# DeltaNet's triangular inverses: blocks of 16 by back substitution on VectorE, TensorE keeps the levels 16, 32 and 64

### What is the reference?

```python
def gated_delta_rule_chunked(q, k, v, g, beta):
    G = jnp.cumsum(g, axis=-1)
    ...
    decay = jnp.exp(jnp.where(lower_incl, G[..., :, None] - G[..., None, :], -jnp.inf))
    kb = k * beta[..., None]
    a_mat = jnp.where(lower_strict, jnp.einsum('bhnid,bhnjd->bhnij', kb, k) * decay, 0.0)
    rhs = jnp.concatenate([v * beta[..., None], kb * jnp.exp(G)[..., None]], axis=-1)
    sol = lax.linalg.triangular_solve(a_mat + jnp.eye(C, dtype=f32), rhs, left_side=True, lower=True)
    u, w = sol[..., :dv], sol[..., dv:]
    qk = jnp.einsum('bhnid,bhnjd->bhnij', q, k) * decay
    ...
```

### Which lines change?

`LEVELS` goes from 7 to 4: the masks of levels 1, 2, 4 and 8 are no longer used on PE; what remains are the levels of block size 16, 32 and 64 (masks `up` from the fifth on, `down` cut to three). The inverses of the diagonal blocks of 16 come from DVE, for all 12 pairs of tile and head of one direction at once, in arrays of 128 partitions x 12 x 16: `dve_dn_decays` (the decays within blocks, by a 32x32 block transpose), `dve_dn_diagonal` (the diagonal blocks of k·k), `dve_dn_blocks` (their product) and 15 steps `dve_dn_substitute` for each direction, each of them a `stream_shuffle` that spreads one row of every block, a product and a difference, with a drain behind each.

A prologue `DN_PRE` of eight visits with two fill steps each does the transposes of k and q and the products k·k and q·k for both tiles. Behind it lies a gap of 16 fill steps, in which DVE does direction 0; direction 1 is done one step behind each of the visits 3 to 17 of the plan (run 0 has visits 0 to 19). `DN_FILL` is 72, so 16 + 16 + 72 fill steps take the place of 104. In the plan v = 0 is now G and E, v = 1 has only DVE work (AT, the spread of the blocks into U, the mask, the transpose to T), v = 2 to 7 are the three levels, v = 8 to 10 the end. `na_norm_due` starts the norms at visits 2, 9, 16, 23 and 76.

```diff
-    ("incl_f", 128), ("incl_b", 128), ("up", 7 * 128), ("down", 7 * 128), ("eye", 128),
+    ("incl_f", 128), ("incl_b", 128), ("up", 7 * 128), ("down", 3 * 128), ("eye", 128), ("blocks", 128),
+    ("tri", 2 * 16), ("eye16", 16),
 ])
+BLOCK = 16
...
+    mask("blocks", r // BLOCK == c // BLOCK)
+    inner = np.arange(BLOCK)[None, :]
+    mask("tri", np.stack([inner > r % BLOCK, inner < r % BLOCK], axis=1))
+    mask("eye16", inner == r % BLOCK)
...
-DN_FILL = 104
+DN_FILL = 72
...
-LEVELS = 7
-DN_UW = 4 + 2 * (LEVELS - 1)
+LEVELS = 4
+DN_UW = 2 + 2 * (LEVELS - 1)
 DN_VISITS = DN_UW + 3
+DN_PRE = [(t, s, b) for t in range(TILES) for s in range(2) for b in range(2)]
+DN_PRE_FILL, DN_GAP = 2, 16
 
...
-    return n >= 2 and v == 0 or n % 2 == 0 and v == DN_UW + 1
+    return n % 2 == 0 and v == DN_UW + 1
...
-DN_WEIGHT = {1: 3, 2: 4, 3: 4}
+DN_WEIGHT = {0: 3, 1: 5, 2: 3}
...
+def pe_dn_pre(k, pe, t, s, b):
...
+    if s == 0:
+        if t == 0:
+            pe.wait_ge(k.dn_tok, b + 1)
+        else:
+            pe.wait_ge(k.dn_kept, b + 1)
+        for h in range(3):
+            pe.transpose(X[:, h, :], k.dn_p[:, 6 + h0 + h, t, :], k.ident)
+            mm = pe.transpose(Y[:, h, :], k.dn_p[:, h0 + h, t, :], k.ident)
+        mm.then_inc(k.dn_tr, 1)
+    else:
+        pe.wait_ge(k.dn_trs, i + 1)
+        for h in range(3):
+            pe.matmul(Y[:, h, :], m.kT[:, h, :], m.kT[:, h, :], start=True, stop=True)
+            mm = pe.matmul(X[:, h, :], m.kT[:, h, :], k.dn_p[:, h0 + h, t, :], start=True, stop=True)
+        mm.then_inc(k.dn_qk, 1)
...
+def act_dn_pre(k, act, t, s, b):
...
+    if s == 0:
+        act.wait_ge(k.dn_tr, i + 1)
+        act.activation(m.kT[:, :, :], X, ACT.Copy)
+        act.activation(k.dn_p[:, h0:h0 + 3, t, :], Y, ACT.Copy).then_inc(k.dn_trs, 1)
+    else:
+        act.wait_ge(k.dn_qk, i + 1)
+        act.activation(k.dn_kk_kept[b][t], Y, ACT.Copy)
+        act.activation(k.dn_qk_kept[b][t], X, ACT.Copy).then_inc(k.dn_kept, 1)
...
+def dve_dn_decays(k, dve, d):
+    G = dn_tokens_of(k.s_G[:, :, 0, :], d)
+    turned, e = k.dn_turned[d], k.dn_N16[:, d, :, :]
+    dve.tensor_copy(turned[:, :, :].rearrange("p (t h) c -> p t h c", t=TILES),
+                    G.unsqueeze(3).broadcast_to([128, TILES, DN_H, 32]))
+    dve.drain()
+    dve.transpose(turned[:, :, :].rearrange("p i c -> p (i c)"), turned[:, :, :].rearrange("p i c -> p (i c)"))
+    dve.drain()
+    halves = k.cs("halves")
+    dve.tensor_scalar(e, turned[:, :, 0:16], halves[:, 0:1], None, ALU.mult)
+    dve.drain()
+    dve.scalar_tensor_tensor(e, turned[:, :, 16:32], halves[:, 1:2], e, ALU.mult, ALU.add)
+    dve.drain()
+    e4 = e.rearrange("p (t h) j -> p t h j", t=TILES)
+    dve.tensor_tensor(e4, e4, G.unsqueeze(3).broadcast_to([128, TILES, DN_H, BLOCK]), ALU.subtract)
+    dve.drain()
+    dve.tensor_scalar(e, e, 0.0, None, ALU.min).then_inc(k.dn_near, 1)
+def act_dn_decays(k, act, d):
+    act.wait_ge(k.dn_near, d + 1)
+    act.activation(k.dn_N16[:, d, :, :], k.dn_N16[:, d, :, :], ACT.Exp).then_inc(k.dn_near_exp, 1)
+def dve_dn_diagonal(k, dve, t, b):
+    dve.wait_ge(k.dn_kept, 2 * t + b + 1)
+    dve.drain()
+    dve.tensor_tensor(k.dn_masked[:, :, :], k.dn_kk_kept[b][t], spread_rows(k.ms("blocks"), 3), ALU.mult)
+    dve.drain()
+    dve.tensor_reduce(k.dn_kk16[:, t, 3 * b:3 * b + 3, :],
+                      k.dn_masked[:, :, :].rearrange("p h (n j) -> p h j n", j=BLOCK), AX, ALU.add)
+def dve_dn_blocks(k, dve, d):
+    N = k.dn_N16[:, d, :, :]
+    N4 = N.rearrange("p (t h) j -> p t h j", t=TILES)
+    dve.wait_ge(k.dn_near_exp, d + 1)
+    dve.drain()
+    dve.tensor_tensor(N4, N4, k.dn_kk16[:, :, :, :], ALU.mult)
+    dve.drain()
+    beta = dn_tokens_of(k.s_beta, d).unsqueeze(3).broadcast_to([128, TILES, DN_H, BLOCK])
+    dve.tensor_tensor(N4, N4, beta, ALU.mult)
+    dve.drain()
+    tri = k.ms("tri")[:, BLOCK * d:BLOCK * d + BLOCK]
+    dve.tensor_tensor(N, N, spread_rows(tri, TILES * DN_H), ALU.mult)
+    dve.tensor_copy(k.dn_U16[d][:, :, :], spread_rows(k.ms("eye16"), TILES * DN_H))
+    dve.drain()
+def dve_dn_substitute(k, dve, d, n):
+    c = BLOCK - 1 - n if d == 0 else n
+    w = slice(c, BLOCK) if d == 0 else slice(0, c + 1)
+    N, U, row, step = k.dn_N16[:, d, :, :], k.dn_U16[d], k.dn_row[d], k.dn_step[d]
+    dve.stream_shuffle(row[:, :, w], U[:, :, w], [BLOCK * (p // BLOCK) + c for p in range(32)])
+    dve.drain()
+    dve.tensor_tensor(step[:, :, w], row[:, :, w], N[:, :, c:c + 1].broadcast_to([128, TILES * DN_H, w.stop - w.start]),
+                      ALU.mult)
+    dve.drain()
+    dve.tensor_tensor(U[:, :, w], U[:, :, w], step[:, :, w], ALU.subtract)
+    dve.drain()
...
-    elif v == 3:
-        pe.wait_ge(k.dn_am, LEVELS * 2 * n + b + 1)
-        if n < 2:
-            pe.wait_ge(k.dn_kept, 4 * n + b + 1)
-        for h in range(3):
-            mm = pe.transpose(Y[:, h, :], m.Am[:, h, :], k.ident)
-        mm.then_inc(k.dn_z, 1)
+    elif v == 1:
+        pass
...
+        at = DN_H * t + h0
+        near = k.dn_U16[d][:, at:at + 3, :].unsqueeze(2).broadcast_to([128, 3, 128 // BLOCK, BLOCK])
+        same = k.ms("blocks").rearrange("p (n j) -> p n j", j=BLOCK).unsqueeze(1)\
+                .broadcast_to([128, 3, 128 // BLOCK, BLOCK])
+        dve.tensor_tensor(m.U[:, :, :].rearrange("p h (n j) -> p h n j", j=BLOCK), near, same, ALU.mult)
         dve.drain()
-        am(0).then_inc(k.dn_am, 1)
-        dve.drain()
-        dve.tensor_tensor(m.U[:, :, :], spread_rows(k.ms("eye"), 3), m.Am[:, :, :], ALU.subtract)
-        dve.drain()
-    elif v == 3:
-        dve.wait_ge(k.dn_z, LEVELS * 2 * n + b + 1)
-        dve.tensor_tensor(m.T[:, :, :], spread_rows(k.ms("eye"), 3), Y, ALU.subtract)
-        am(1).then_inc(k.dn_am, 1)
-    elif 4 <= v < DN_UW:
-        level = (v - 4) // 2 + 1
+        am(1)
+        dve.transpose(m.T[:, :, :].rearrange("p h d -> p (h d)"), m.U[:, :, :].rearrange("p h d -> p (h d)"))\
+           .then_inc(k.dn_am, 1)
...
-    end = 4 * (na_norm_chunk(k, c).q0 + 4) - k.dn_start
-    return min(next(i for i in range(len(DN_PLAN)) if dn_at(i + 1) >= end) + 3, len(DN_PLAN) - 8)
+    end = 4 * (na_norm_chunk(k, c).q0 + 4) - k.dn_start - DN_PRE_FILL * len(DN_PRE) - DN_GAP
+    due = next(i for i in range(len(DN_PLAN)) if dn_at(i + 1) >= end) + 3
+    return min(max(due, 2 + 7 * c), len(DN_PLAN) - 8)
...
     pe_fill(k, pe, 7)
+    for t, s, b in DN_PRE:
+        pe_fill(k, pe, DN_PRE_FILL)
+        pe_dn_pre(k, pe, t, s, b)
+    pe_fill(k, pe, DN_GAP)
...
+    for i, (t, s, b) in enumerate(DN_PRE):
+        act_fill(k, act, DN_PRE_FILL)
+        act_dn_pre(k, act, t, s, b)
+        if i < 2:
+            act_dn_decays(k, act, i)
+        if i == 5:
+            act.wait_ge(k.okv_saved, 16)
+    act_fill(k, act, DN_GAP)
...
     qk_gain(k, dve, 29, "na_q", "na_k")
+    for i, (t, s, b) in enumerate(DN_PRE):
+        dve_fill(k, dve, DN_PRE_FILL)
+        if i < 2:
+            dve_dn_decays(k, dve, i)
+        if s == 1:
+            dve_dn_diagonal(k, dve, t, b)
+    dve_dn_blocks(k, dve, 0)
+    for n in range(BLOCK - 1):
+        if n % 4 == 0:
+            dve_fill(k, dve, DN_GAP // 4)
+        dve_dn_substitute(k, dve, 0, n)
     for i, (n, b, v) in enumerate(DN_PLAN):
-        late = dn_quota(i) if 1 <= v <= 3 else 0
+        late = dn_quota(i) if v <= 1 else 0
         dve_fill(k, dve, dn_quota(i) - late)
         dve_na_norm(k, dve, i)
         dve_dn_visit(k, dve, n, b, v)
         dve_fill(k, dve, late)
+        if i == 2:
+            dve_dn_blocks(k, dve, 1)
+        elif 2 < i < 2 + BLOCK:
+            dve_dn_substitute(k, dve, 1, i - 3)
```

More of the change, by code:

```diff
@@ L109, in shape_constants @@
     put("causal", np.where(r >= c, 0.0, NEG))
+    put("halves", np.concatenate([r // BLOCK % 2 == 0, r // BLOCK % 2 == 1], axis=1))
     m = np.zeros((128, MASK_W), np.float32)
@@ L123, in shape_constants @@
     mask("up", np.stack([level(1 << n) for n in range(7)], axis=1))
-    mask("down", np.stack([level(1 << n).T for n in range(7)], axis=1))
+    mask("down", np.stack([level(1 << n).T for n in range(4, 7)], axis=1))
     mask("eye", r == c)
+    mask("blocks", r // BLOCK == c // BLOCK)
+    inner = np.arange(BLOCK)[None, :]
+    mask("tri", np.stack([inner > r % BLOCK, inner < r % BLOCK], axis=1))
+    mask("eye16", inner == r % BLOCK)
     return f, m
@@ L261, in even_memory @@
     k.d_O = region("d_O", 13056, [128, 6, TILES, 128])
+    k.dn_kk16 = region("dn_kk16", 13056, [128, TILES, DN_H, BLOCK])
+    k.dn_N16 = region("dn_N16", 13248, [128, 2, TILES * DN_H, BLOCK])
+    k.dn_U16 = [region(f"dn_U16_{d}", (14368, 24240)[d], [128, TILES * DN_H, BLOCK]) for d in range(2)]
+    k.dn_turned = [region(f"dn_turned{d}", (6144, 9216)[d], [128, TILES * DN_H, 32]) for d in range(2)]
+    k.dn_row = [region(f"dn_row{d}", (6144, 9216)[d], [128, TILES * DN_H, BLOCK]) for d in range(2)]
+    k.dn_step = [region(f"dn_step{d}", (6336, 9408)[d], [128, TILES * DN_H, BLOCK]) for d in range(2)]
```

(44 more changed lines are left out.)

35 lines of the change are left out of this document (11 added, 24 removed).

### What did one profiled run look like?

The page is one execution under the profiler, slowest core; times in us unless marked ns, Lnnn a source line. Parts: engine busy times, 40 slices in busy tenths (PEclk is TensorE's granted clock), DMA queues, the critical chain, the costliest instruction groups (busy, mean ns, idle before and its releaser), DMA issues.

```text
span 2982.7 us, 36267 instructions
## 1 busy us (share of the span) xinstructions
PE 2960.7 (99%) x14736; PEld 2530.5 (85%) x14736; DVE 1790.1 (60%) x2334; ACT 1530.2 (51%) x2375; POOL 9.5 (0%) x10
## 2 busy tenths in 40 slices
PE   8999999999999999999999999999999999999999
PEld 7888888888888889998888888888999888888887
DVE  6876665656564655756755455555765766445554
...
GB/s 368 175 181 112 73 114 127 192 218 205 167 159 187 183 214 183 172 147 184 163 163 196 195 197 217 191 185 191 205 150 177 161 164 170 197 195 205 207 184 155
DMA packets 274454, 539.06 MB, mean 181 GB/s; under 512 B 9040, under 2 KB 50128, under 8 KB 271984
## 3 DMA queue, kind: packets, MB, share of 16 engines
...
## 4 chain that ended last, share of the span: by engine, by line
PE 96%; DVE 2%; ACT 1%; DVEq 0%; issue 0%; DMA 0%; ACTq 0%; SPq 0%
PE acc L385 29%; PE acc L387 29%; PE acc L386 29%; PE tb L685 1%; PE tb L924 1%; DVE w_lo L348 1%; PE tb L2337 1%; PE tb L934 1%; PE tb L1206 0%; PE tb L928 0%; ACT w_hi L330 0%; PE tb L2221 0%; PE tb L2209 0%; PE tb L2207 0%; PE tb L1789 0%; PE tb L1774 0%
## 5 line engine op out<-in xcount | busy, mean ns | idle before, releaser
L348 DVE TENSOR_TENSOR w_lo<-raw,w_hi 128x1024 fp32r<-128x1024 f32 (+3 forms) x1008 | 1141.4, 1171 | 587.8 <-ACT w_hi L330 577.3
L330 ACT ACTIVATE w_hi<-raw 128x1024 fp32r<-128x1024 f32 (+3 forms) x1008 | 985.6, 1016 | 554.3 <-PE acc L387 512.8
L385 PE MATMUL acc<-w_hi,x_hi 128*128 128x512 f32 (+4 forms) x2880 | 1117.5, 388 | 7.7 <-DVE w_lo L348 7.7
L387 PE MATMUL acc<-w_hi,x_lo 128*128 128x512 f32 (+4 forms) x2880 | 1085.5, 377 | 0.0
L386 PE MATMUL acc<-w_lo,x_hi 128*128 128x512 f32 (+4 forms) x2880 | 1083.4, 376 | 0.0
L385 PEld LDWEIGHTS acc<-w_hi,x_hi 128*128 128x128 f32 x2880 | 542.4, 188 | 92.9 <-DVE w_lo L348 7.7
L387 PEld LDWEIGHTS acc<-w_hi,x_lo 128*128 128x128 f32 x2880 | 541.3, 188 | 92.2
L386 PEld LDWEIGHTS acc<-w_lo,x_hi 128*128 128x128 f32 x2880 | 542.8, 188 | 85.1
L385 PE MATMUL acc<-w_hi,mB_hi 128*128 128x512 f32 x256 | 100.6, 393 | 0.0
L387 PE MATMUL acc<-w_hi,mB_lo 128*128 128x512 f32 x256 | 99.8, 390 | 0.0
L386 PE MATMUL acc<-w_lo,mB_hi 128*128 128x512 f32 x256 | 99.6, 389 | 0.0
...
## 6 DMA issues: line engine op xcount, KB each, us to landing
...
```

Of the source, the lines that this page charges most:

```text
L330: act.activation(k.w_hi[:, a % HI_SLOTS, rows, :width], k.raw[:, a % SLOTS, rows, :width], ACT.Copy).then_inc(k.hi_ready, 1)
L348: e.tensor_tensor(k.w_lo[:, a % SLOTS, rows, :width], k.raw[:, a % SLOTS, rows, :width], k.w_hi[:, a % HI_SLOTS, rows, :width].bitcast(F32 ...
L385: pe.matmul(out, x_hi[:, tok], wh, start=first, stop=False)
L387: mm = pe.matmul(out, x_lo[:, tok], wh, start=False, stop=last)
```

### How long did it take before?

| what | us |
|---|---|
| median of three runs (2984.58 to 2984.7) | 2984.67 |
| the profiled execution, whole | 2984.46 |
| its span, first to last instruction | 2982.7 |
| PE, DVE, ACT busy in the span | 2960.7, 1790.1, 1530.2 |
| the DeltaNet stage | 206 to 456 |

### What was predicted before the run?

PE, busy 99% of the span, was taken to bound the kernel, with DVE coming late in run 0. -42.7 + 22.4 + 3 - 2.0 = -19.3 from 2984.5 gave 2965 us, range 2950 to 2980 (chance 0.67).

### Faster or slower?

Faster: a run takes 0.69% less time than it did.

The changed kernel takes **2964.2 us** (median of four runs, 2963.37 to 2964.56) beside 2984.66 for the kernel before in the same session: a ratio of 0.9931, interval 0.9919 to 0.9943, 20.5 us less. The forecast was 2965.

The account below looks back on a forecast made before the run.

Parts of the forecast that it names:

- What PE loses: PE's visits in the eight half-runs: dropped y and z visits and transposes save 5.34 us each, 42.7 us in all.
- When DVE arrives: DVE in the gap: diagonal, set-up, weight splits and 15 steps bring it into run 0 at 29.7 us.
- rival (2): Substitution steps on DVE: dear shuffle lane load makes the kernel slower, 3000 us at 1.28 us a load; chance 0.11.
- The lower bound of the load: Shuffle's lane list on DVE: load priced between zero and 1.28 us, 0.10 taken for each step.
- How late run 1 begins: PE wants run 1's tokens at 60.6 us, DVE gives them at 83.0: PE waits +22.4 us.
- 20 us or more, all on DVE: Expected sign in the profile afterwards: PE's waits from the gap to run 0's end, all for DVE.
- ACT's table loads: Three norm pieces in run 0, two 1.28 us loads each, delay ACT's copies: 0 to 3 x 3.1 us, taken as +3.
- Runs 1 to 3 as today: DVE catches up within run 1, so runs 1 to 3 keep the waits they have today.
- the text's own signs of being wrong: Shuffle far longer than a copy of its width, PE's waits spread over runs 1 to 3, DVE idle in run 0.
- rival (3): TensorE's clock falls at the first wait and the token wait, +2.4 to 5 us: 2969 us; chance 0.10.
- rival (1): DeltaNet stage: DVE's late work is hidden, so the full gain stays: 2940 us; chance 0.12.
- - 2.0: Run 0's present PE waits (1.2 and 0.8 us) lie inside the new one, so they are subtracted.

Follow-up runs that it names:

- The kernel without the levels: Kernel before with LEVELS = 4 and nothing in their place (levels 16, 32 and 64 left out, inverse not the reference's): 2940.68 us.
- runs with later norms: Changed kernel, norm chunks 2 to 4 at visits 24, 38, 52, fifth at 76: 2964.53 us; with unread PE matmuls before four waits 2961.56; with direction 1's steps later 2963.58.
- the clock kept through the first wait: Changed kernel plus 24 matmuls of 128x128, product unread, ahead of run 0's first visit's wait: 2963.58 us.
- the steps later: Changed kernel with direction 1's 15 substitution steps behind visits 22 to 36 (run 1) instead of 3 to 17: 2955.51 us; with 24 and 14 unread matmuls before two waits 2955.53.

### Why was the prediction right, point by point?

**What PE loses**: -42.7 predicted; 41.0 by the window of the kernel after. The kernel without the levels, which keeps level 0's transposes, lost 40.5 where the same prices make 40.1. Right, 2 us too large.

**When DVE arrives**: the sum had it enter run 0 at 29.7 us behind PE's start of the gap (235.45), which is 265.1; it did at 264.79. Inside, small errors nearly cancel: the last diagonal took 2.8 us (2.5 in the sum), the set-up 1.5 (1.7) and the 15 steps 15.9 (16.4). The diagonal's reduction was priced like any 384 columns and is half again as long; DVE's groups by shape of the kernel after show it and the new transpose:

```profile
L966 DVE TENSOR_REDUCE dn_kk<-dn_masked 128x48 f32<-128x384 f32 x4 | 3.3, 832 | 0.3
...
L1132 DVE STREAM_TRANSPOSE dn<-dn 128x384 f32<-128x384 f32 x8 | 4.6, 572 | 0.0
```

The step was put at 1.09 and takes 1.06, so rival (2), the dear shuffle, is out. The lower bound of the load, zero, was nearly the truth (0.10 taken, 0.014 measured), and the rest of the step was put 0.06 too low. A whole shuffle lasts 0.20 us from 12 to 48 columns, 0.26 from 60 to 96, 0.32 from 108 to 144 and 0.37 from 156 to 180: in steps of 48 columns, where a product grows evenly from 24 columns on. The estimate of 0.27 for the fixed part alone from the Trainium skill ("VectorE: DVE Perf Modes", The perf-mode tier table), taken from wide shuffles, was too large for narrow ones.

**How late run 1 begins**: 60.6 us behind 235.45 is 296.05 unhindered; it began at 316.80, 20.7 late where 22.4 was forecast, or 25.4 with the +3 for ACT on top. DVE's tokens came 81.3 us behind 235.45 (83.0 in the sum), and PE was waiting for them: the path was right. The first y visit waits 5.93 us ("some 6"). But the lateness is not all waiting, as the text had it ("20 us or more, all on DVE"): PE's idle time in run 0 is 15.3, 3.1 of it on ACT; another 2.4 (270 to 280) is slow matmuls, and the last 3.1 is PE's own work, which took 63.7 us and not 60.6. DVE is busy 51.5 of run 0's 58.1 us and not without idle time: its waits are some 2 us, and the drains of its 15 steps some 3 us of the rest.

**ACT's table loads**: +3 predicted, taken out of 0 to 9; 1.6 and 1.5 us of waits of PE for ACT measured. The place is right, the sum not so clearly: in both cases ACT had first waited 4.8 and 5.0 us for DVE's sum of the norm (L1208), and the end of run 0 is set by DVE, on whose way only the wait of 1.37 us at 300.27 stands behind such a load. No run took these loads away. The runs with later norms show that the same loads can hold visits back in runs 2 and 3 as well (2.1 and 2.8).

**Runs 1 to 3 as today**: 9.9 us of idle time where 6.9 stood, and 1.3 of slower matmuls. This step was short by 4.3, and one of the text's own signs of being wrong, waits of PE spread over runs 1 to 3, came true in part: 9.9 of 25.2. The first y visits of runs 1 to 3 wait 5.6 us for DVE's transposed blocks (L1132: 11.5 less run 0's 5.93), and the kernel without the steps still waits there, so it is not the steps' load alone; why it grew was not tried by itself.

**The clock**, rival (3) at 0.10: it did fall, twice, and the rival gave 2969. Its fact was right, and so was the first of its two places; the second fall comes near 331, behind a y visit of run 1, and not at the token wait. Its price was too high: the falls in the changed kernel make 3.7 us of slow work, but with the clock kept through the first wait the whole takes 2963.58, as good as the same. The Trainium skill ("TensorE: Matmul & The Clock Gate", What's actually happening) has the array slow down when idle; the fills behind the 5.93 us wait agree, 0.43 us apart. Whether such a fall costs anything differs from case to case: 3.4 us of slow work were free with the steps later, 3 of 7 were paid with the norms later.

**The full gain**, rival (1) at 2940: the kernel without the levels shows about that time, 2940.7, and the change stays 23.5 above it. DVE's work was not hidden: 15.4 of the 23.5 go when the steps are left out. The other 8.1, the rest of DVE's new work or the order of the fills, were not taken apart.

In one line: -41.0 + 16.7 + 3.7 = -20.6 stands where the text had -42.7 + 22.4 + 3 - 2.0 = -19.3. The gain was put 1.7 too high and the loss 3.0, so the end agrees better than the terms. By runs it shows more: run 0's loss was put at 23.4 (22.4 + 3 - 2.0) and is 16.1 (13.7 more idle time and 2.4 of slow matmuls), that of runs 1 to 3 at nothing and is 4.3. That DVE's serial work makes run 1 late was foreseen; that the time came out within 1 us is partly luck.
